# A hybrid attention layer on eight cores: a second buffer for the first pair's gate, other rules for filler work, and a reordered tail

**Profiler page.** One profiled execution on the slowest core, in us unless ns is written; L12 is line 12 of the kernel. 1 busy time (PEld: TensorE's weight loads), 2 busy tenths in 40 slices (PEclk: granted clock), 3 DMA queues, 4 the chain that ended last, 5 costly groups with the idle time before them and its releaser, 6 DMA issues.

```text
span 1595.0 us, 56093 instructions; the slowest of 8 cores (1575.4 to 1595.0 us)
## 1 busy us (share of the span) xinstructions
PE 1473.3 (92%) x22931; PEld 743.7 (47%) x22978; DVE 800.4 (50%) x1082; ACT 1390.1 (87%) x1957; POOL 420.9 (26%) x450
## 2 busy tenths in 40 slices
PE   3889999999996999989999999999999999999996
PEld 1434444444442555444555445455445445555552
DVE  6868878878867541102542111353111245656556
ACT  3588888788775999889989989999899999899996
POOL 2224454444576321101132111023111103322010
PEclk9999999999997999999999999999999999999998
DMA  7962344234114402222013223012213200434443
GB/s 189 207 202 94 110 152 156 89 97 156 58 50 124 114 16 88 78 77 76 16 29 92 88 78 105 29 36 68 78 57 102 76 9 16 142 140 161 145 173 136
DMA packets 43961, 155.95 MB, mean 98 GB/s; under 512 B 5568, under 2 KB 7232, under 8 KB 41408
## 3 DMA queue, kind: packets, MB, share of 16 engines
q1 hardware_dynamic: 41696, 144.90, 27.8%
q0 software_dynamic: 2016, 7.47, 3.1%
HBM read 106.86 MB, written 52.95 MB: 100 GB/s over the span
## 4 chain that ended last, share of the span: by engine, by line
PE 72%; ACT 12%; issue 6%; DMA 5%; DVE 4%; POOL 0%; SPq 0%; DVEq 0%; ACTq 0%; POOLq 0%
PE psx L1228 25%; PE psx L1254 12%; PE psx L1074 12%; ACT pt L1402 10%; PE psx L1207 6%; PE psx L1270 6%; DMA xt<-xt 2%; PE psx L1087 2%; PE psx L1135 2%; PE psx L1124 2%; PE psx L1145 1%; DMA tab_spill<-sin 1%; PE psx L1104 1%; DMA ga<-g_spill 1%; PE psx L1191 1%
## 5 line engine op out<-in xcount | busy, mean ns | idle before, releaser
L1402 ACT ACTIVATE pt<-psx 128x512 bf16<-128x512 f32 (+2 forms) x1306 | 1000.6, 900 | 58.9 <-PE psx L1228 55.2
L1228 PE MATMUL psx<-qr,kt 128*32 128x512 bf16 (+3 forms) x9216 | 747.5, 366 | 20.9 <-issue 8.3
L1228 PEld LDWEIGHTS psx<-qr,kt 128*32 128x32 bf16 x9216 | 301.2, 96 | 350.7 <-issue 244.1
L1254 PE MATMUL psx<-pt,vp 128*32 128x512 bf16 (+3 forms) x4608 | 342.4, 364 | 7.0 <-issue 3.8
L1627 DVE TENSOR_TENSOR rr<-psx,xo 128x512 f32<-128x512 f32 x124 | 85.4, 690 | 408.0 <-PE psx L1207 408.0
L1270 PE MATMUL psx<-pt,vp 128*32 128x512 bf16 (+3 forms) x2304 | 226.9, 363 | 0.3 <-issue 0.3
L1790 POOL TENSOR_TENSOR ps<-px,eb 128x512 bf16<-128x512 f32 x128 | 169.6, 1345 | 179.4 <-ACT px L1371 151.9
L1817 POOL COPY swp<-rc 64x512 f32<-64x512 f32 x31 | 18.8, 606 | 732.8 <-DVE rc L1670 732.8
L1207 PE MATMUL psx<-wo,g 128*32 128x512 bf16 x1792 | 161.8, 388 | 16.8 <-DVE rr L1627 12.5
L1254 PEld LDWEIGHTS psx<-pt,vp 128*32 128x32 bf16 x4608 | 137.2, 97 | 67.9 <-issue 13.4
L1074 PE MATMUL psx<-ho,w3g 128*128 128x512 bf16 x499 | 117.7, 379 | 5.3 <-DVE qst L1549 3.6
(11 more groups left out here) (154 smaller groups left out, 1698.6 us busy)
## 6 DMA issues: line engine op xcount, KB each, us to landing
xt<-xt SPq DMA_DIRECT2D x15, 2048.0 KB, 9.3
xo<-x_own SPq DMA_DIRECT2D x32, 512.0 KB, 4.7
r_spill<-rr SPq DMA_DIRECT2D x32, 512.0 KB, 3.0
xo<-r_spill SPq DMA_DIRECT2D x30, 512.0 KB, 3.8
out<-ob SPq DMA_DIRECT2D x30, 512.0 KB, 3.1
q_spill<-qst SPq DMA_DIRECT2D x32, 256.0 KB, 3.3
g_spill<-sg SPq DMA_DIRECT2D x16, 512.0 KB, 3.6
qr<-q_spill SPq DMA_DIRECT2D x32, 256.0 KB, 3.6
```

What stands on the lines that cost most here:

```text
L1228: m = e.matmul(PSX[rows, o:o + 512 - c0], lhsT=KT[hh][:, k0:k0 + 32], rhs=QR[m_ % 4][:, hh, c0:512], start=True, stop=not (diag and t == 0))
L1254: m = e.matmul(bank(VB)[32 * c:32 * c + 32, c0:512], lhsT=VP[:, kbs[t], 2 * hh, 32 * half:32 * half + 32], rhs=PT[(2 * d + hh) % 5][:, t, ...
L1402: m = e.activation(out=PT[k % 5][:, part, 0:w], in_=src, func=AF.Exp)
```

**Old kernel.**

| what | value |
|---|---|
| time, median of 3 runs | 1595.88 us (1593.86 to 1600.67) |
| profiled execution: its time, its span | 1596.75 us, 1595.0 us |
| span of the cores | 1575.4 to 1595.0 us |
| granted TensorE clock of the cores | 0.978 to 0.982 |
| PE busy | 1473.3 us (92%) |
| ACT busy | 1390.1 us (87%) |
| DVE busy | 800.4 us (50%) |
| exponentials of the second phase, L1402 | 1000.6 us |
| score matmuls, L1228 | 747.5 us |

**Task.**

```python
D_MODEL, BATCH, SEQ = 1024, 4, 8192
h = rmsnorm(x, norm_gain)
q_lat, kv_lat, k_rope, q_s, k_s, v_s, gate = jnp.split(h @ w_in, offs, axis=-1)
# mla_group: 8 heads, scores over 64 + 32 dimensions, causal softmax, values of 64
o_a = mla_group(q_lat, kv_lat, k_rope, positions, q_a_norm, w_q_b, kv_a_norm, w_kv_b)
# swa_group: window of 128, 8 heads, 2 key/value heads
o_b = swa_group(q_s, k_s, v_s, positions, rel_bias, sinks)
y = jnp.concatenate([o_a, o_b], axis=-1) * jax.nn.silu(gate)
x = x + y @ w_out
return rmsnorm(x, final_norm)
```

**Change tried.**

- `GA` becomes two buffers; the load for slab n waits for the `os` groups of slab n-2 instead of n-1, and stands one slab earlier in the order of transfers.
- A filler may be placed on a bank that has not been read yet only when one of the next builds is really due (`hard`), not whenever it is `urgent`.
- Scores wait for the build of their keys alone; the products wait for that of the values.
- No final norm or output block but those of the last two rows of slab 6 in the output order (blocks 26 and 27) is put behind the last slot any more. For block 27 the square moves to ScalarE, behind the copy of the last row sums, and so does the norm; their two output blocks on VectorE come after the last reciprocal.
- The norm's scratch is used in place and moves in memory; the last output block is made and stored in two halves.

```diff
--- before.py
+++ after.py
@@ -473,7 +473,7 @@
         SWP = pa.get("swp", [64, 512], F32)
         RC = [pa.get("rc0", [128, 512], F32), SB("rc1", [128, 512], F32, pt_off + 8192)]
         pt4_off = pa.p
-        GA = SB("ga", [128, 512], BF16, pt4_off + 2048)
+        GA = [SB("ga0", [128, 512], BF16, pt4_off + 2048)]
         assert pt4_off + 3072 <= B0
 
         pb = Arena(B0, SBUF_END)
@@ -488,7 +488,8 @@
         JNK = pb.get("jnk", [128, 1024], BF16)
         YA = [pb.get("ya%d" % i, [128, 512], F32) for i in range(2)]
         XG = [SB("xg%d" % i, [128, 1024], F32, g_off + 4096 * i) for i in range(2)]
-        SS4 = pb.get("ss4", [128, 2, 3, 2], F32)
+        GA += [pb.get("ga1", [128, 512], BF16)]
+        SS4 = SB("ss4", [128, 2, 2], F32, pt_off + 10240)
         PT = [SB("pt%d" % i, [128, 2, 512], BF16, pt_off + 2048 * i if i < 4 else pt4_off) for i in range(5)]
 
 
@@ -548,7 +549,7 @@
         s_pv = sem("values_then_sums_accumulated")
         s_af = sem("accumulators_read")
         s_sm = sem("row_sum_joined")
-        s_gal = sem("first_pair_gate_loaded")
+        s_gal = [sem("first_pair_gate%d_loaded" % i) for i in range(2)]
         s_ga = sem("first_pair_y_gated")
         s_rj = sem("joined_sum_reciprocal_made")
         s_sp = sem("reciprocal_spread")
@@ -693,7 +694,8 @@
             if s == last_slot(j) and hh == 0:
                 reader += 1400.0
             while n_here < 3 and (debt >= 0.5 * UNIT or urgent or at_split // n_os and k >= NS - 14):
-                spare = [b for b in ready if b != open_bank and (ready[b] <= now or urgent)]
+                hard = any(due <= k + n for n, (en, first, due) in enumerate(keys[:24]))
+                spare = [b for b in ready if b != open_bank and (ready[b] <= now or hard)]
                 if keys and keys[0][1] <= k and spare and (reader <= now + 1500.0 or urgent):
                     en, _, due = keys.pop(0)
                     assert k <= due, (en, k, due)
@@ -724,8 +726,9 @@
                         if hf == 1:
                             last_piece[(kind, 4 * jj + i)] = k
                             if kind == "op" and i % 2 == 1:
-                                on_at.setdefault(min(k + 8, NS), []).append(2 * jj + i // 2)
-                                ob_at.setdefault(min(k + 10, NS), []).extend([4 * jj + i - 1, 4 * jj + i])
+                                tail = jj == NSL - 2 and i == 3
+                                on_at.setdefault(NS if tail else min(k + 8, NS - 1), []).append(2 * jj + i // 2)
+                                ob_at.setdefault(NS if tail else min(k + 10, NS - 1), []).extend([4 * jj + i - 1, 4 * jj + i])
                     urgent = False
                 else:
                     break
@@ -750,14 +753,13 @@
             for i in range(max(0, n - 3), n):
                 q.wait_ge(s_qd[i % 3], 16 * (i // 3 + 1))
 
-        def wait_built(q, p, kb):
+        def wait_built(q, p, kb, kind):
 
             if p == 0 and kb < 8:
                 for k in range(4):
                     q.wait_ge(free_sem("b", k), freed("b", k))
             else:
-                for kind in ("kn", "v"):
-                    wait_read(q, (kind, p, kb // 4))
+                wait_read(q, (kind, p, kb // 4))
 
         def wait_read(q, key):
 
@@ -775,6 +777,10 @@
         def out_home(b):
 
             return OB[b % 2] if b < NOB - 2 else XO[b % 2]
+
+        def out_parts(b):
+
+            return [slice(0, 512), slice(512, 1024)] if b == NOB - 1 else [slice(0, 1024)]
 
         def vector_order():
 
@@ -805,15 +811,14 @@
                         b = 4 * en[1] + en[2]
                         if en[3] == 0 and b >= 4:
                             urgent.append((at, 0.0, ("by", ("ob", b - 4))))
-                        if en[3] == 1:
+                        if en[3] == 1 and b < NOB - 5:
                             behind.append((at + 1100.0 + 216.0 * (n + 1) + 700.0, 1310.0, ("jnk", b)))
                     urgent.append((at + 1100.0 + 216.0 * (n + 1), 1400.0 if en[0] == "kn" else 700.0, ("fill", en)))
                 for m in on_at.get(k, []):
                     urgent.append((at, 0.0, ("by", ("jnk", 2 * m + 1))))
                 for b in ob_at.get(k, []):
                     behind.append((start[min(k + 1, NS)], 1250.0, ("ob", b)))
-            for b in ob_at.get(NS, []):
-                behind.append((start[NS], 1250.0, ("ob", b)))
+            assert ob_at.get(NS, []) == [NOB - 6, NOB - 5] and on_at[NS] == [NOB // 2 - 3]
             behind.sort(key=lambda en: en[0])
             after = {("gy", jj): [("rec", cidx[(3, later[jj])] if jj < NSL - 1 else cidx[(2, later[jj])])] for jj in range(NSL)}
             after.update({("ga", j): [("rec", cidx[(0, j)])] for j in range(NSL)})
@@ -980,7 +985,7 @@
             for m in range(2 * NSL):
                 events.append((4 + 16 * m if m < 4 else last_piece[halves[4 * (m - 4) + 3]], 1, "g", m))
             for m in range(NSL):
-                events.append((12 if m == 0 else last_piece[("os", 4 * m - 1)], 1, "a", m))
+                events.append((12 + 4 * m if m < 2 else last_piece[("os", 4 * m - 5)], 1, "a", m))
             for m in range(2 * NOB):
                 if m < 2 * NOB - 2:
                     events.append((24 + 4 * m if m < 2 else last_piece[halves[m - 2]] + 0.5 + 0.001 * m, 2, "x", m))
@@ -1018,13 +1023,13 @@
                     e.dma_start(out=G[n % 4][:], in_=g_dram[n if n < NSL else later[n - NSL], :, half:half + 4, :]).then_inc(s_gl[n % 4], 16)
                     last.append((s_gl[n % 4], 16 * (n // 4 + 1)))
                 elif kind == "a":
-                    if n == 0:
+                    if n < 2:
                         wait_q_stored(q, 4 * NSL)
                     else:
-                        wait_filled(q, ("os", n - 1, 3, 1))
+                        wait_filled(q, ("os", n - 2, 3, 1))
                     transfer_before(last)
-                    e.dma_start(out=GA[:], in_=g_dram[n, :, 0, :]).then_inc(s_gal, 16)
-                    last.append((s_gal, 16 * (n + 1)))
+                    e.dma_start(out=GA[n % 2][:], in_=g_dram[n, :, 0, :]).then_inc(s_gal[n % 2], 16)
+                    last.append((s_gal[n % 2], 16 * (n // 2 + 1)))
                 elif kind == "x":
                     if n >= 2:
                         part, b = halves[n - 2]
@@ -1055,13 +1060,14 @@
                     e.dma_start(out=r_dram[n * 128:(n + 1) * 128, :], in_=RR[n % 4][:]).then_inc(s_rst[n % 4], 16)
                     last.append((s_rst[n % 4], 16 * (n // 4 + 1)))
                 else:
-                    q.wait_ge(s_ob, n + 1)
-                    if n < NOB - 3:
-                        transfer_before(last)
-                    e.dma_start(out=out_d[out_rows(n) * 128:(out_rows(n) + 1) * 128, :], in_=out_home(n)[:]).then_inc(s_out[n % 2], 16)
+                    for i, cols in enumerate(out_parts(n)):
+                        q.wait_ge(s_ob, n + 1 + i)
+                        if n < NOB - 3:
+                            transfer_before(last)
+                        e.dma_start(out=out_d[out_rows(n) * 128:(out_rows(n) + 1) * 128, cols], in_=out_home(n)[:, cols]).then_inc(s_out[n % 2], 16)
                     last.append((s_out[n % 2], 16 * (n // 2 + 1)))
             for k in range(2):
-                q.wait_ge(s_out[k], 16 * NOB // 2)
+                q.wait_ge(s_out[k], 16 * (NOB // 2 + k))
 
         def pe_prog(e):
             q = Eng(e)
@@ -1196,7 +1202,7 @@
                         kc, Y = 4 + pc, G[j % 4][:, pc, :]
                         q.wait_ge(s_gl[j % 4], 16 * (j // 4 + 1))
                     elif en[0] == "os":
-                        kc, Y = 0, GA
+                        kc, Y = 0, GA[j % 2]
                         q.wait_ge(s_ga, j + 1)
                     else:
                         kc, Y = pc + 1, G[(NSL + j) % 4][:, pc + 1, :]
@@ -1222,7 +1228,7 @@
                         q.wait_ge(s_free[bk], uses[bk])
                     for kbs, c0, at in pieces:
                         kb, o = kbs[t], bk * 512 + at
-                        wait_built(q, p, kb)
+                        wait_built(q, p, kb, "kn")
                         for c in range(4):
                             rows, k0 = slice(32 * c, 32 * c + 32), kb * 128 + 32 * c
                             m = e.matmul(PSX[rows, o:o + 512 - c0], lhsT=KT[hh][:, k0:k0 + 32], rhs=QR[m_ % 4][:, hh, c0:512],
@@ -1249,6 +1255,7 @@
                 last = s == last_slot(j)
                 for n, t in enumerate((1, 0)):
                     for i, (kbs, c0, at) in enumerate(pieces):
+                        wait_built(q, p, kbs[t], "v")
                         for c in range(4):
                             hh, half = c % 2, c // 2
                             m = e.matmul(bank(VB)[32 * c:32 * c + 32, c0:512], lhsT=VP[:, kbs[t], 2 * hh, 32 * half:32 * half + 32],
@@ -1387,9 +1394,17 @@
                 q.wait_ge(s_osq, 2 * m + 2)
                 if m >= 2:
```

(34 more changed lines are left out.)

**Outcome.** The kernel now needs 1.1% less time.

| | before | after |
|---|---|---|
| time, median of 4 runs | 1595.99 us | 1579.51 us |
| ratio, 95% interval | | 0.9893 [0.9857, 0.9928] |
| spans of the cores | 1575.4 to 1595.0 us | 1563.7 to 1573.8 us |
| granted TensorE clock of the cores | 0.978 to 0.982 | 0.980 to 0.985 |

The kernel became 16.5 us faster. In two of the 19 executions of the kernel before that the experiments are measured against, and in two of the ten of the kernel with the narrower waits and the filler rule alone, the cores of one die ran at a lower granted clock and took longer, up to 1773.78 us; they count in the medians, but in no ratio, interval or mean. The lines of the page of after that answer to those of before: the span, the busy times, and from part 5 the exponentials and the score matmuls (busy, mean ns of one, idle before and what ended most of it).

The account below looks back on a forecast made before the run. Attention phase bound by ScalarE's exponentials and TensorE's matmuls in lockstep, so TensorE stalls are paid in full. 1595.9 - 15 - 3 - 1.5 + 2.5 - 0.6 = about 1578 us, put at 1581 us for another limit, range 1573 to 1590 us.

Parts of the forecast that it names:

- The term of 15 us for the gate: Attention phase: four TensorE stalls of 3 to 5 us behind the late gate load, about 15 us, nearly all removed.
- The filler rule and the narrower waits: Attention phase: fillers held back until their bank is read and scores waiting for keys alone save 3 us, a guess.
- The slower outcome that the prediction feared: Middle stage: clustered held-back fillers stall ScalarE like the gate tile, and the tail adds 2.5 us; about 1598 us, slower 0.03.
- The tail: Execution's end: norm and two output blocks leaving the loop save 1.5 us, but add 2.5 us after the reciprocal.
- the halved last store: Execution's end: storing the last output block in halves saves perhaps 0.6 us, estimated as half of one block.
- the reserve of 3 us: Whole kernel: another limit may take back some of the gain, so 1581 us was put instead of about 1578 us.

Follow-up runs that it names:

- run 19: The kernel before, unchanged, executed 19 times beside the experiments on the same chip; median 1598.53 us.

**Why the prediction was right, and where one of its terms was off.**

The prediction was 1581 us, from 1573 to 1590 us, and the kernel took 1579.5 us where the one before took 1596.0 us, a ratio of 0.989 with an interval of 0.986 to 0.993. The kernel before, run 19 more times beside the experiments, took 1598.5 us, so a median of four runs is itself uncertain by 2 to 3 us. Below, "mean span" is the span averaged over the eight cores and over all executions of a kernel (17 of the kernel before, 4 to 10 of the others); it fell from 1589.7 to 1570.5 us, by 19.2 us. The attention phase runs from the first to the last exponential, the end from the last sum matmul to the end of the span; both are means over the eight cores of one profiled execution.

**The main cause** is the second buffer for the first pair's gate, with the load one slab earlier. With that part alone the kernel took 1581.0 us beside 1598.5 us of the kernel before (ratio 0.989); with all parts but that one it took 1597.1 us (ratio 1.000). The first gave 16.1 us of the mean span, the second 0.6 us.

**How a late load of 128 KB stalls two engines.** The prediction said that VectorE, waiting for the load, holds up the bank read that stands behind the gate multiplication in its list. The timeline of before around 715 us shows it from load to exponential:

```profile
711.25 0.32 SPq L1026 DMA_DIRECT2D ga<-g_spill  x1
...
715.27 0.43 DVE L1704 TENSOR_TENSOR ga<-ga,yt 128x512 bf16<-128x512 bf16 x1 [10.65 <-DMA ga<-g_spill]
715.62 0.68 DVE L1627 TENSOR_TENSOR rr<-psx,xo 128x512 f32<-128x512 f32 x1
...
716.56 0.62 PE L1207 MATMUL psx<-wo,g 128*32 128x512 bf16 x4 [3.94 <-DVE rr L1627]
716.94 1.09 PE L1228 MATMUL psx<-qr,kt 128*32 128x512 bf16 x8
...
718.14 1.02 ACT L1402 ACTIVATE pt<-psx 128x1024 bf16<-128x1024 f32 x1 [4.39 <-PE psx L1228]
719.84 1.02 ACT L1402 ACTIVATE pt<-psx 128x1024 bf16<-128x1024 f32 x1 [0.68 <-PE psx L1228]
721.98 2.17 ACT L1402 ACTIVATE pt<-psx 128x1024 bf16<-128x1024 f32 x4 [1.11 <-PE psx L1228]
```

The load can be issued only at 711.25 us, when the last matmul that reads the single buffer has run. VectorE has stood idle for 10.65 us and makes the product at 715.27 us; only then does it read the bank (`rr`), and TensorE, which needs that bank for its next filler, stands for 3.94 us; ScalarE runs out of scores and stands for 4.39 us. Of VectorE's 45.4 us of waiting only the end of each wait counts, by which the bank read comes late: behind a wait of 13.03 us at 1134 us TensorE stood for 2.45 us, behind this one of 10.65 us for 3.94 us.

**The term of 15 us for the gate was right in mechanism and a little low.** With the buffer alone the attention phase is 14.8 us shorter (1059.6 to 1044.8 us), the mean span 16.1 us, and the time of the slowest core 17.6 us (1598.5 to 1581.0 us). The count of places was one short. The prediction went by TensorE's four waits for the bank read. There is a fifth place, where what stood behind the gate multiplication was the read of the accumulators (timeline of before):

```profile
1197.38 0.43 DVE L1704 TENSOR_TENSOR ga<-ga,yt 128x512 bf16<-128x512 bf16 x1 [1.75 <-DMA ga<-g_spill]
...
1197.90 0.69 DVE L1668 COPY ya<-psx 128x512 f32<-128x512 f32 x1
...
1198.74 0.62 PE L1254 MATMUL psx<-pt,vp 128*32 128x512 bf16 x8 [1.76 <-DVE ya L1668]
...
1199.89 3.02 ACT L1402 ACTIVATE pt<-psx 128x1024 bf16<-128x1024 f32 x3 [2.21 <-PE psx L1228]
```

On the slowest core the five places cost ScalarE 2.83 + 4.39 + 3.71 + 3.31 + 2.21 = 16.5 us at once and some 4.4 us right behind, at TensorE's lower clock, about 4.2 us a place, within the 3 to 5 us that the prediction gave to each.

**The filler rule and the narrower waits were booked at 3 us, and gave them.** Alone they left the time of the slowest core at a ratio of 0.999, with an interval of 0.998 to 1.000, but the mean span fell by 2.9 us (1589.7 to 1586.8 us). The 3 us were a guess from what idle time was left, and no row carried it; a row could have. Right behind the start of the attention phase, the timeline of before shows key and value builds that wait for VectorE to read their bank:

```profile
514.91 0.40 PE L1185 MATMUL psx<-kvn,wkv 128*32 128x512 bf16 x4 [1.64 <-DVE kt L1607]
...
516.96 0.41 PE L1191 MATMUL psx<-wkv,kvn 128*32 128x128 bf16 x16 [0.34 <-DVE kt L1607]
...
518.32 0.41 PE L1191 MATMUL psx<-wkv,kvn 128*32 128x128 bf16 x16 [0.95 <-DVE vp L1611]
```

On the mean of the cores these waits come to 2.9 us up to 540 us, in the kernel before and with the buffer alone (2.8 us); in every kernel with the filler rule and the narrower waits they are gone (0.1 us at most). It is what the filler rule is for, to place no build on a bank that has not been read unless it is due. The two parts were not tried apart, so how much of the 2.9 us the narrower waits have is open. The slower outcome that the prediction feared, held-back fillers in clusters that stall ScalarE, did not come.

**The tail: the price at the end was near, by a partly different way, and what it frees is not settled.** Moving two output blocks behind the last reciprocal was to cost 2.5 us and to free 1.5 us in the loop. With the old tail put back in the changed kernel, the end fell from 22.8 to 20.1 us, by 2.7 us. Of these, 2.1 us are TensorE's longer wait for the last gated tile (4.96 us in place of 2.85 us on every core). About 0.4 us more come behind it: the last 48 matmuls took 4.8 us in the mean of the cores with the new tail and 3.6 us with the old one, since more of them ran at TensorE's lower clock, and the last VectorE instruction ends that much later. The attention phase grew by 2.2 us when the old tail was put back, and the mean spans are level (1570.5 us with the new tail, 1570.9 us with the old one, each good to 0.7 us). Where both kernels have one gate buffer, the one with the new tail has a mean span 2.2 us longer and an attention phase only 0.4 us shorter. So the new tail gains nothing that a run shows.

**The step that was wrong is the halved last store.** Making and storing the last output block in two halves was to save 0.6 us and saved nothing: with the old tail and the halved store the end is 20.1 us, as in the kernel before. The 0.6 us were half of a block's time on VectorE, but both halves have to be made before the last of them can be stored. The timeline of before has the last two blocks, whole, in 2.48 us:

```profile
1589.43 2.48 DVE L1646 SCALAR_TENSOR_TENSOR xo<-rr,ss,fg 128x1024 f32<-128x1024 f32 x2
```

With the last block in halves they take 2.60 us. What could have become shorter is the time from the last VectorE instruction to the end of the span, as the last store is half as large, and it did not: in the mean of the cores it is 3.2 us with the halves and the old tail, 3.2 us with the whole store and the second buffer alone, 3.4 us in the kernel before and 3.4 us in the changed one. The Trainium skill, "DMA: Bandwidth & Descriptors", section "Anatomy of one DMA", gives about 2.0 us of a transfer made on GpSimd's path as fixed whatever the size, and the rest as bytes over 436 GB/s. This store goes by another queue; the trace agrees in that little hangs on the size, but the 0.6 us that the rate would give for half of 512 KB, an estimate from that section, do not show.

**The sum.** Booked were -15 for the buffer, -3 for rule and waits, -1.5 and +2.5 for the tail, -0.6 for the store, together -17.6 us. Measured in the mean span: -16.1 for the buffer alone, -2.9 for rule and waits alone, -0.4 (within the scatter of 0.9) for the new tail in the changed kernel, nothing for the store; together -19.4 us, where before and after differ by 19.2 us. The 3 us that the prediction kept back for another limit were not needed: no new wait of the size of the old ones appeared in the attention phase, ScalarE still waits 28.8 us for scores, and in the middle stage TensorE ran at a granted clock of 1.00. That 1581 us lies within 2 us of the measured 1579.5 us is in part luck. The prediction took 15 us off the 1595.9 us that it knew; against the 19 later runs of the kernel before (1598.5 us) the change is worth 19 us, and the buffer's 1 us too little and the reserve of 3 us both erred to the slow side.

**What to carry to other kernels.**

Look at an engine that is half idle by what stands behind its longest wait: if that is the read of a PSUM bank which the busy engine needs next, a wait for a small load is paid by the busy engines. Here a load of 128 KB into a single buffer cost 16 to 18 us of 1598 us. Ask of each single buffer which instruction frees it and which needs it again; where the two are a few microseconds apart, the transfer stands in the path, and a second buffer, here 1 KB per partition, takes it out. Work moved out of a full loop into the serial end must be priced at both ends: here 2.7 us were paid at the end, and between 0.4 and 2.2 us came back. A part worth 3 us was invisible in the slowest core's time and clear in the span averaged over all cores and executions; one profiled execution can mislead by as much.

**What the runs showed of the hardware.**

A TensorE stall of some microseconds can cost more than itself, since the granted clock falls after it. It did after each of the four stalls of 2.5 to 3.9 us for the bank read (0.86 to 0.94 over the 25 to 27 us around each), and not after the one of 1.76 us at 1199 us (1.00). Around the longest, in the kernel before, TensorE was busy 4.06 of the 8 us up to 718 us, and the next 8 us ran at 0.76 of the clock, though TensorE was busy all the time (stretches of 8 us; columns as for the 300 us above):

```profile
710.00:718.00 8.00, 4.06 (x67) 1.89 (x60) 1.03 (x2) 3.75 (x6) 0.00 (x0) 0.82 0.37 121
718.00:726.00 8.00, 8.00 (x135) 4.07 (x125) 1.98 (x3) 5.66 (x8) 1.67 (x3) 0.76 0.43 128
726.00:734.00 8.00, 8.00 (x188) 4.53 (x180) 1.75 (x1) 8.00 (x12) 3.90 (x6) 1.00 0.02 4
```

A granted clock of 0.76 over a stretch is a mix of the two levels, 1.2 and 2.4 GHz; at the lower one the eight score matmuls took 1.09 us, at the upper 0.62 us. In the same stretches after the change the clock was 1.00. The Trainium skill, "TensorE: Matmul & The Clock Gate", Part 1, describes these two levels, the lower one after idleness; the trace agrees.

The length of a stall alone does not settle it. In the four kernels with the old tail, TensorE waits 2.85 us before the last 48 matmuls on every core; on 13 of these 32 cores they then took 2.77 us, at a granted clock of 1.00, and on the others 4.0 to 4.5 us, in part at the lower level. After the wait of 4.96 us in the two kernels with the new tail they took 4.0 to 5.3 us on all 16 cores.
